# Adding a layer's last expert to the rows on chip instead of through its scatter

## The chip, the cores and the metric

One core of one Trainium2 chip runs the whole program. The metric is the device time of one execution in microseconds; the median of several runs is given for the kernel before. A profiled execution of the same kernel gives the trace from which all the rows below are taken. TensorE (PE) multiplies matrices into PSUM, VectorE (DVE) and ScalarE (ACT) work elementwise, GpSimd (POOL) does small statistics and issues the indirect transfers, and SyncE (SP) issues the weight loads. All transfers of all queues run on the same 16 DMA engines of the core.

## The reference

One step of a two-layer backbone on 640 token rows (512 latent, 128 context) of width 1024, in float32:

```
h  = rms(x, norm1_g) * (1 + sc1) + sh1
x  = x + g1 * mixers(h)              # four head groups, one input and one output projection
h2 = rms(x, norm2_g) * (1 + sc2) + sh2
x  = x + g2 * experts(h2)
```

The expert layer lets each of 16 experts choose tokens: 64 of the latent rows and 16 of the context rows with the highest router weight. It gathers these 80 rows, applies SwiGLU with three 1024x1024 matrices, scales by the router's weight and adds the result back to the rows:

```
xe  = h[idx];  hid = silu(xe @ wg) * (xe @ wu);  ye = (hid @ wd) * gate
out = zeros(n, d).at[idx].add(ye)
```

After the second layer each row gets a last RMS norm with `final_g`. The rows of one expert are distinct; a row can be chosen by several experts.

## The kernel before

The program is written engine by engine, with semaphores between the engines. The 640 rows are five tiles (t = 0 to 4) of 128 rows. Between the stages they live in device memory, in `x_rows`; the normalised rows from which the experts gather are in `xn_rows`.

**Weights.** SP streams every weight through `ring`, six slots of 2 MB (three matrices of two halves), in an order written out by hand. A slot's load waits for TensorE's last use of the slot (`slot_used`), so the stream runs ahead of TensorE as far as the slots allow. In the expert stage each of the 16 passes uses all six slots: gate, up, down. While the last pass of layer 0 runs, SP already issues layer 1's `w_in` (four halves) and the first `w_mod` (two halves) behind the last `exp_w_down`.

**One expert pass.** PE runs the gate columns (ACT applies Silu, L1051 and L1053), the up columns (DVE multiplies, L1397), turns the rows of the next expert (L738), runs the down columns (DVE copies, L1406 and L1408), and turns the result back (L775) into PSUM banks 4 and 5. DVE scales it into `yb` (L1410, signal `e_y`). POOL then issues the scatter with accumulation into `x_rows` (L1560), waits until it has landed (L1562) and only then counts `rows_added`, which DVE waits for before it overwrites the index (L1390). All four engines run the 16 passes of a layer as a counted loop (`Fori`).

**From layer 0 to layer 1.** ACT waits for the 16th scatter (L812), loads the five row tiles `xt[t]` (L814), and takes the sum of squares of each (L820). POOL turns a sum into a reciprocal root (L1444, L1445; `norm_stat`), DVE scales the tile (L1129, `normalise`), PE turns it (L443, `step_x`), ACT and DVE copy the two halves into `H` (L826, L1135). Two row tiles must be in `H` before the first input projection, step `("j", 0)` (L477 to L479), starts; it also needs all four halves of `w_in`. `ORDER` and `TAKE_ORDER` give the order of the steps of a layer: x turns a tile, j is the projection of a tile, q turns its queries and keys into `qkT` (L492), f is a projection of channels (L506).

**The end.** After layer 1 ACT waits for the last scatter, loads five tiles `xf[:, t, :]` (L1059), squares them (L1064); POOL takes the roots, DVE scales (L1419) and SP writes each tile out (L390).

TensorE's code has a padding of no-operations ahead of the loop of layer 1 (`LOOP_PAD = (0, 76)`).

Of the kernel before, what the change touches and what calls it, by code (L numbers as in the profile page):

```python
# [7 lines left out]
def backbone_step_kernel(nc, ins, outs):  # L8
# [8 lines left out]
    P = 128  # L17
    D = 1024
# [18 lines left out]
    with ctx:  # L37
# [20 lines left out]
        lamc = [cst[:, 1091 + 2 * l:1093 + 2 * l] for l in range(LAYERS)]  # L58
        scT = sb("scT", [P, KD, 32])
# [55 lines left out]
        xt = [poolD[:, 0:D], y[:, 0:D], arena[:, 16210:16210 + D], soft[:, 2176:2176 + D], arena[:, 13530:13530 + D]]  # L115
# [27 lines left out]
        early_rows = [gated[:, 256 * i:256 * i + 256] for i in range(3)]  # L143
        late_cols = gated[:, 768:784]
# [62 lines left out]
        fin_x = [sem(f"fin_x{t}") for t in range(NT)]  # L207
# [21 lines left out]
        FIRST = ((4, 5, 2), (22, 23, 21))  # L229
        FIRST_EXPERT = ((2, 0, 1), (0, 2, 1))  # L230
# [164 lines left out]
        def _(pe):  # L395
# [33 lines left out]
            for l in range(LAYERS):  # L429
# [34 lines left out]
                def step_j(l, t):  # L464
# [5 lines left out]
                    if t == 0:  # L470
                        for s in range(2):
                            pe.wait_ge(slot_ready[lo + s], 16 * (LOADS["in_lo", l][1] + 1))
                            pe.wait_ge(slot_ready[hi + s], 16 * (LOADS["in_hi", l][1] + 1))
# [310 lines left out]


        @block.scalar
        def _(act):
# [20 lines left out]
            for l in range(LAYERS):  # L808

                if l:  # L810
                    act.wait_ge(e_xe, 17 * l)
                    act.wait_ge(e_scat, 16 * EXPERTS * l)  # L812
                    for t in range(NT):
                        act.dma_start(xt[t], x_rows(l, t)).then_inc(x_loaded[t], 16)  # L814

                def squares(l, t):
                    act.wait_ge(x_loaded[t], 16 * (l + 1))
# [152 lines left out]
                for g in range(STEPS):  # L970
                    if g == NG:
                        wait_apart(act, gates_saved, 32 * l + 16)
                        for v in range(2):
                            act.dma_start(gb1[:, v, :], modg[l, 0, v:v + 1, :].to_broadcast([P, D]))\
                               .then_inc(g_loaded, 16)
                        for t in range(2):
# [70 lines left out]
                with act.Fori(0, EXPERTS) as e:  # L1047
# [9 lines left out]
            act.wait_ge(e_scat, 16 * EXPERTS * LAYERS)  # L1057
            for t in range(NT):
                act.dma_start(xf[:, t, :], x_dram[t * P:(t + 1) * P, :]).then_inc(fin_x[t], 16)  # L1059
            for t in range(NT):  # L1060
                act.wait_ge(fin_x[t], 16)
# [6 lines left out]
        def _(dve):  # L1068
# [41 lines left out]
            def shift_and_scale(l, n):  # L1110
# [4 lines left out]
                last.then_inc(mods_ready, 1)  # L1115

            for l in range(LAYERS):
# [256 lines left out]
                V.tensor_copy(idxT[0:CAP, EXPERTS:EXPERTS + 1], PS[0:CAP, 3, 0:1])  # L1374
                V.tensor_copy(gateT[0:CAP, 0:EXPERTS], PS[0:CAP, 3, 16:16 + EXPERTS])
# [10 lines left out]
                def expert(l, e):  # L1386
# [6 lines left out]
                    V.tensor_copy(idx_in[0:CAP, :], idxT[0:CAP, bass.ds(e + 1, 1)]).then_inc(e_idx, 1)  # L1393

# [18 lines left out]
                with dve.Fori(0, EXPERTS) as e:  # L1413
                    expert(l, e)

            dve.wait_ge(fin_g, 16)
            for t in range(NT):
                dve.wait_ge(fin_r, t + 1)
# [5 lines left out]
        def _(pool):  # L1424
# [26 lines left out]
            for l in range(LAYERS):  # L1451
# [102 lines left out]
                def expert(l, e):  # L1554
# [3 lines left out]
                    gather()  # L1558
                    reach(e_y, done + 1 + CREDIT)
# [5 lines left out]
                with pool.Fori(0, EXPERTS) as e:  # L1565
                    expert(l, e)

            for t in range(NT):
# [5 lines left out]
CONST_WORDS, PARAM_WORDS = 1095, 2048  # L1574
# [118 lines left out]
```

## Time and profile before

| | us |
|---|---|
| median of 3 runs | 2039.86 (2038.81 to 2039.9) |
| the profiled execution | 2038.71 |
| its span in the trace | 2036.9 |
| DVE has the last `yb` of layer 0 (start + duration of L1410) | 1014.41 |
| first product of the first input projection of layer 1 | 1038.40 |
| DVE has the last `yb` of layer 1 | 2012.94 |
| last scaling of a tile ends | 2033.89 |

The times inside are counted from the start of the span. PE is busy for 1726.2 us of it (85%), DVE 582.2, ACT 518.6, POOL 289.2. A busy share is an average over stages with different limits: in the two expert stages the DMA engines are busy without a break, in the mixer stages hardly at all.

### The profile page before, as it was taken

The page shows a single profiled execution, that of the slowest core. Times are in us where ns is not written, and L with a number is a line of the kernel's source. Part 1 is how long each engine was busy: PE and PEld are TensorE (multiplying, and loading weights), DVE is VectorE, ACT ScalarE, POOL GpSimd, SP SyncE. Part 2 cuts the span into 40 slices and gives each one's busy share as a digit, 9 for nine tenths or more (in the row PEclk, how much of TensorE's full clock was granted, in tenths as well). Part 3 has the DMA queues.
Part 4 walks back from the last instruction along what each step waited for, and adds up shares of the span by engine and source line. Part 5 has one row for each costly group of instructions (what it writes and reads, how often), then busy time and mean ns, then how long its engine had stood idle before and what let it go on. Part 6 is the DMA issues. An engine that isn't in the chain of part 4 may idle for free.

```text
span 2036.9 us, 65158 instructions
## 1 busy us (share of the span) xinstructions
PE 1726.2 (85%) x29816; PEld 1373.7 (67%) x29816; DVE 582.2 (29%) x971; ACT 518.6 (25%) x1286; POOL 289.2 (14%) x292
## 2 busy tenths in 40 slices
PE   4999889984999888888769968999379998989894
PEld 2555466453999888888735535655279998888884
DVE  2168466242111101011123774742501110101011
ACT  2122366111221212121221315641122121212212
POOL 1166200000000000000011680000000000000001
PEclk7999889986999999999979978999589999999997
DMA  9220911247999999999950228012369999999996
GB/s 391 105 83 0 364 59 43 83 171 256 376 388 392 395 389 400 389 400 390 400 200 1 83 92 329 2 63 93 117 243 381 395 393 388 400 388 399 388 396 257
DMA packets 136647, 533.77 MB, mean 262 GB/s; under 512 B 5888, under 2 KB 6976, under 8 KB 136320
## 3 DMA queue, kind: packets, MB, share of 16 engines
q1 hardware_dynamic: 121616, 482.53, 60.3%
q0 software_dynamic: 6336, 21.63, 4.5%
q10 hardware_dynamic: 8624, 28.61, 3.8%
q8 instruction: 51, 0.84, 0.2%
q14 instruction: 20, 0.16, 0.0%
HBM read 508.33 MB, written 24.41 MB: 262 GB/s over the span
## 4 chain that ended last, share of the span: by engine, by line
PE 44%; DMA 32%; SPq 9%; DVE 7%; issue 4%; ACT 2%; POOL 2%; ACTq 0%; POOLq 0%; DVEq 0%; PEldq 0%; PEld 0%
DMA ring<-in_exp_w_down 16%; PE PS L752 13%; SPq L345 9%; PE PS L672 7%; DMA ring<-in_exp_w_up 5%; PE PS L506 4%; DMA x_rows<-arena 4%; DMA arena<-xn_rows,arena 4%; DMA ring<-in_w_mod 3%; PE PS L565 3%; PE PS L582 2%; PE PS L477 2%; PE PS L478 2%; DVE arena L1201 1%; PE PS L411 1%
## 5 line engine op out<-in xcount | busy, mean ns | idle before, releaser
L752 PE MATMUL PS<-arena,ring 128*64 128x80 f32 x24576 | 898.2, 233 | 97.4 <-DMA ring<-in_exp_w_up 41.6
L752 PEld LDWEIGHTS PS<-arena,ring 128*64 128x64 f32 x24576 | 876.7, 137 | 121.3 <-DMA ring<-in_exp_w_up 48.4
L1039 ACT ACTIVATE arena<-PS,modB,modA 128x64 f32<-128x64 f32 (+1 forms) x544 | 153.5, 421 | 405.6 <-PE PS L738 405.6
L1560 POOL DMA_INDIRECT x_rows<-arena x32 | 45.7, 1429 | 756.6 <-DVE arena L1410 756.6
L672 PE MATMUL PS<-ring,H 128*128 128x512 f32 x320 | 139.2, 593 | 0.0
L1397 DVE TENSOR_TENSOR arena<-arena,PS 128x320 f32<-128x320 f32 x64 | 31.4, 490 | 326.1 <-PE PS L752 326.1
L672 PEld LDWEIGHTS PS<-ring,H 128*128 128x128 f32 x320 | 60.0, 190 | 71.9 <-issue 71.7
L506 PE MATMUL PS<-H,ring 128*128 128x512 f32 x192 | 104.6, 628 | 3.4 <-ACT H L826 3.4
L1051 ACT ACTIVATE arena<-PS 128x320 f32<-128x320 f32 x32 | 14.0, 438 | 346.0 <-PE PS L752 346.0
L1201 DVE SCALAR_TENSOR_TENSOR arena<-arena,par 128x655 f32<-128x655 f32 x72 | 99.0, 1375 | 2.2
L1268 DVE TENSOR_REDUCE stat<-PS 128x2 f32<-128x1280 f32 (+1 forms) x54 | 75.5, 1400 | 62.0 <-PE PS L552 53.5
L1515 POOL TENSOR_TENSOR arena<-arena 128x655 f32<-128x655 f32 x46 | 80.4, 1747 | 73.2 <-ACT arena L877 66.8
L411 PE MATMUL PS<-ring,scT 128*32 128x256 f32 x768 | 55.3, 446 | 41.3 <-DMA ring<-in_w_mod 33.4
L1444 POOL TENSOR_SCALAR stat<-stat 128x1 f32<-128x1 f32 (+2 forms) x45 | 13.6, 302 | 525.5 <-DVE stat L1297 257.3
L954 ACT ACTIVATE arena<-PS,stat 128x640 f32<-128x640 f32 (+1 forms) x120 | 83.8, 707 | 12.1 <-DVE stat L1268 12.1
L477 PE MATMUL PS<-ring,H 128*128 128x512 f32 x160 | 82.5, 597 | 1.4 <-issue 0.8
L1390 DVE COPY arena<-arena 80x1 f32 x32 | 4.8, 150 | 270.9 <-POOLq L1563 259.9
L478 PE MATMUL PS<-ring,H 128*128 128x512 f32 x160 | 81.7, 592 | 0.0
L1547 POOL DMA_INDIRECT arena<-xn_rows,arena x34 | 31.4, 923 | 325.8 <-DVE arena L1393 254.2
L565 PE MATMUL PS<-cst,arena 128*128 128x128 f32 x336 | 60.0, 303 | 17.7 <-ACT arena L961 11.0
L565 PEld LDWEIGHTS PS<-cst,arena 128*128 128x128 f32 x336 | 38.1, 148 | 52.3 <-issue 29.7
L507 PEld LDWEIGHTS PS<-H,ring 128*128 128x128 f32 x192 | 38.2, 199 | 49.5 <-issue 49.5
(191 smaller groups left out, 1733.9 us busy)
## 6 DMA issues: line engine op xcount, KB each, us to landing
ring<-in_exp_w_down SPq DMA_DIRECT2D x64, 2048.0 KB, 26.5
ring<-in_exp_w_gate SPq DMA_DIRECT2D x64, 2048.0 KB, 24.6
ring<-in_exp_w_up SPq DMA_DIRECT2D x64, 2048.0 KB, 25.0
ring<-in_w_mod SPq DMA_DIRECT2D x24, 2048.0 KB, 18.3
ring<-in_w_in SPq DMA_DIRECT2D x8, 2048.0 KB, 27.6
ring<-in_w_out SPq DMA_DIRECT2D x4, 2048.0 KB, 22.6
arena<-x_rows ACTq DMA_DIRECT2D x15, 512.0 KB, 6.7
x_rows<-arena ACTq DMA_DIRECT2D x10, 512.0 KB, 2.6
```

The costliest lines, as they stand in the source:

```text
L345: sp.dma_start(ring[:, s, :, :], src.rearrange("(k p) n -> p k n", p=P)).then_inc(slot_ready[s], 16)
L411: last = mm(PS[32 * q:32 * q + 32, bank, 0:256], scT[:, k, :], ring[:, 2 * m + h, kk, q * 256:(q + 1) * 256], start=(k == 0), stop=(k == K ...
L477: mm(PS[:, b0, :], lhs, ring[:, lo + s, kk, 0:512], start=(k == 0), stop=(k == KD - 1))
L478: mm(PS[:, b0 + 1, :], lhs, ring[:, hi + s, kk, 256:768], start=(k == 0), stop=(k == KD - 1))
L506: mm(PS[:, b0, :], lhs, H[:, k, 0:LAT], start=(k == 0), stop=(k == KD - 1))
L565: last = tr(T_BANK[:, i * P:(i + 1) * P], probs_at(*JOBS[j][:2])[:, c * P:(c + 1) * P], ident[:, :])
L672: last = mm(PS[:, 2 * (t % 2) + c, :], H[:, k, t * P:(t + 1) * P], ring[:, wout + k // 4, k % 4, c * 512:(c + 1) * 512], start=(k == 0), s ...
L752: last = mm(PS[r0:r0 + HD, b0 + j // 4, (j % 4) * CAP:(j % 4 + 1) * CAP], halves[:, s, k * 512 + (j % 4) * P + r0:k * 512 + (j % 4) * P + ...
L954: do(probs_at(g, a), scores_at(g, a), ACT.Exp, bias=stat[:, c:c + 1], accum_out=sum_slot(g, a)).then_inc(t_exp, 1)
L1039: last = do(xeT[:, jj, c0:c1], PS[:, 6 + part, j * CAP + c0:j * CAP + c1], ACT.Identity, bias=modB[:, 1, v, jj:jj + 1], scale=modA[:, 1, v ...
L1201: link(V.scalar_tensor_tensor(y3[:, i, :], u[:, i, k:k + OUTW], cwT[:, i, k:k + 1], y3[:, i, :], ALU.mult, ALU.add))
L1515: G.tensor_tensor(tapsum, tapsum, prod[(n - 1) % 4], ALU.add).then_inc(tap_added, 1)
```

## The change

The last pass of a layer is taken out of the loop on ACT, DVE and POOL (TensorE and SP keep their loops).

- ACT issues the loads of the five row tiles in the middle of the last pass, after its two Silu, when the 15th scatter has landed. In layer 1 they go into `xf`.
- DVE builds `picked` in the last pass: five pieces of 80 x 128, one at the place where an expert's row number meets a token's number. A constant of 128 more words (`steps`) is loaded for it.
- When `yb` is there, TensorE multiplies `picked` (turned) by `yb`: two products of 128 x 512 with a contraction of 80 for each of the five tiles, into banks 0, 2, 4, 6 and 2.
- DVE adds each product to its row tile (`add_last`), three before the first `normalise`, one between the first and the second, one behind the second; at the end three before the first scaling and one each before the next two.
- ACT's squares wait for these sums instead of for the loads.
- POOL, in the last pass of layer 0, waits for the five loads, then for `yb`, scatters as before (layer 1 reads `x_rows` again later) and waits for its landing. In layer 1 it leaves the scatter out.
- `xt[3]` and `xt[4]` move to the first words of the arena, where the turned queries and keys go, and steps x 3 and x 4 of layer 1 are put ahead of q 0.
- The first j step of layer 1 waits for all five sums.

```
@@ xt @@
-        xt = [poolD[:, 0:D], y[:, 0:D], arena[:, 16210:16210 + D], soft[:, 2176:2176 + D], arena[:, 13530:13530 + D]]
+        xt = [poolD[:, 0:D], y[:, 0:D], arena[:, 16210:16210 + D], arena[:, 0:D], arena[:, D:2 * D]]
@@ tensor, behind the loop of a layer @@
+                pe.wait_ge(e_y, EXPERTS * (l + 1) + CREDIT)
+                for t in range(NT):
+                    if t == 3:
+                        pe.wait_ge(e_xe, 17 * (l + 1))
+                    if t == 4:
+                        pe.wait_ge(rows_summed, NT * l + 2)
+                    for c in range(2):
+                        last = mm(PS[:, LAST_BANK[t] + c, :], picked[0:CAP, t * P:(t + 1) * P],
+                                  yb[0:CAP, c * 512:(c + 1) * 512], start=True, stop=True)
+                    last.then_inc(rows_mm, 1)
@@ scalar, start of layer 1 and the squares @@
                 if l:
                     act.wait_ge(e_xe, 17 * l)
-                    act.wait_ge(e_scat, 16 * EXPERTS * l)
-                    for t in range(NT):
-                        act.dma_start(xt[t], x_rows(l, t)).then_inc(x_loaded[t], 16)
 
                 def squares(l, t):
-                    act.wait_ge(x_loaded[t], 16 * (l + 1))
+                    if l:
+                        act.wait_ge(rows_summed, NT * (l - 1) + t + 1)
+                    else:
+                        act.wait_ge(x_loaded[t], 16)
@@ scalar, the last pass @@
                     do(sil[:, HALF:2 * HALF], PS[:, 1, 0:HALF], ACT.Silu).then_inc(e_sil, 1)
+                    if last:
+                        act.wait_ge(e_scat, 16 * done)
+                        for t in range(NT):
+                            act.dma_start(xt[t] if l + 1 < LAYERS else xf[:, t, :], x_dram[t * P:(t + 1) * P, :])\
+                                .then_inc(x_loaded[t], 16)
                     take_rows(l, e + 1)
@@ vector @@
+            def add_last(l, t):
+                dve.wait_ge(rows_mm, NT * l + t + 1)
+                dve.wait_ge(x_loaded[t], 16 * (l + 2))
+                dst = xt[t] if l + 1 < LAYERS else xf[:, t, :]
+                V.tensor_tensor(dst, dst, pair(LAST_BANK[t]), ALU.add).then_inc(rows_summed, 1)
...
+                if l:
+                    for t in range(3):
+                        add_last(l - 1, t)
                 normalise(l, 0)
+                if l:
+                    add_last(l - 1, 3)
                 normalise(l, 1)
+                if l:
+                    add_last(l - 1, 4)
...
+                    if last:
+                        for t in range(NT):
+                            V.tensor_scalar(picked[0:CAP, t * P:(t + 1) * P], steps[0:CAP, :], float(t * P),
+                                            idx_last[0:CAP, 0:1], ALU.add, ALU.is_equal)
...
+            for t in range(3):
+                add_last(LAYERS - 1, t)
             for t in range(NT):
+                if t in (1, 2):
+                    add_last(LAYERS - 1, t + 2)
                 dve.wait_ge(fin_r, t + 1)
@@ gpsimd, the last pass @@
                     gather()
+                    if last:
+                        for t in range(NT):
+                            reach(x_loaded[t], 16 * (l + 2))
+                        if l + 1 == LAYERS:
+                            return
                     reach(e_y, done + 1 + CREDIT)
@@ orders of layer 1 @@
-         (("x", 0), ("x", 1), ("j", 0), ("x", 2), ("j", 1), ("q", 0), ("x", 3), ("x", 4), ("f", 2), ...
+         (("x", 0), ("x", 1), ("j", 0), ("x", 2), ("j", 1), ("x", 3), ("x", 4), ("q", 0), ("f", 2), ...
```

## Rows read from the trace of the kernel before

**Rows 1.** Busy time by stretch: us, each engine, TensorE's granted clock, DMA share, GB/s.

```profile
560.00:1000.00 440.00, 400.74 (x10578) 384.63 (x10574) 48.83 (x108) 87.64 (x249) 31.24 (x27) 1.00 1.03 393
```

**Rows 2.** Timeline, last pass of layer 0: start, us, engine, line, [idle before <-releaser].

```profile
988.80 0.44 ACT L1053 ACTIVATE arena<-PS 128x320 f32<-128x320 f32 x1 [4.04 <-PE PS L752]
989.48 0.15 DVE L1390 COPY arena<-arena 80x1 f32 x1 [8.60 <-POOLq L1563]
...
1007.16 4.71 PE L752 MATMUL PS<-arena,ring 128*64 128x80 f32 x128 [0.40 <-DMA ring<-in_exp_w_down]
```

**Rows 3.** Chain of waits from the last `yb` of layer 0: start, us, what.

```profile
1013.13 1.29 DVE arena L1410
...
1015.24 7.59 DMA x_rows<-arena
```

**Rows 4.** Timeline, start of layer 1.

```profile
1029.62 1.06 ACT L820 ACTIVATE arena<-arena 128x1024 bf16<-128x1024 f32 x1 [24.40 <-DMA arena<-x_rows]
...
1030.97 0.19 POOL L1444 TENSOR_SCALAR stat<-stat 128x1 f32<-128x1 f32 x1 [14.31 <-ACT arena L820]
...
1031.95 0.75 DVE L1129 TENSOR_SCALAR arena<-arena,stat 128x1024 f32<-128x1024 f32 x1 [17.54 <-POOL stat L1445]
...
1036.67 1.94 PE L443 MATMUL PS<-cst,arena 128*128 128x128 f32 x8 [1.94 <-DVE H L1135]
...
1038.40 1.67 PE L477 MATMUL PS<-ring,H 128*128 128x512 f32 x2
```

**Rows 5.** DMA queues from 980 to 1045: packets, MB, share of 16 engines.

```profile
q10 hardware_dynamic: 720, 2.62, 10.1%
```

**Rows 6.** DMA queues from 1032 to 1036 (q1 is SP's, q10 is ACT's).

```profile
q1 hardware_dynamic: 212, 0.87, 53.5%
q10 hardware_dynamic: 209, 0.79, 49.3%
```

**Rows 7.** DMA issues from 1000 to 1001: KB each, us to landing.

```profile
ring<-in_w_in SPq DMA_DIRECT2D x1, 2048.0 KB, 30.8
```

**Rows 8.** Busy time by stretch, around falls and rises of TensorE's clock.

```profile
1010.00:1015.00 5.00, 3.06 (x62) 2.45 (x58) 1.77 (x2) 0.00 (x0) 0.00 (x0) 1.00 1.03 410
...
1016.00:1017.00 1.00, 0.00 (x0) 0.00 (x0) 0.00 (x0) 0.00 (x0) 0.66 (x1) 0.50 1.02 410
1079.00:1080.00 1.00, 0.74 (x7) 0.50 (x5) 0.22 (x1) 0.23 (x1) 0.10 (x2) 1.00 0.00 0
...
1086.00:1087.00 1.00, 1.00 (x3) 0.48 (x3) 0.96 (x2) 0.00 (x0) 1.00 (x2) 0.50 0.00 0
```

**Rows 9.** Timeline of PE, first pass of layer 1's experts.

```profile
1514.23 7.54 PE L752 MATMUL PS<-arena,ring 128*64 128x80 f32 x165 [4.78 <-issue]
```

**Rows 10.** Chain of waits, an output projection of one tile (16 products, two records each).

```profile
366.36 13.73 PE PS L672 x32
```

**Rows 11.** Groups of instructions of DVE by shape: count, busy, mean ns.

```profile
L1323 DVE TENSOR_TENSOR arena<-PS,arena 128x1024 f32<-128x1024 f32 x10 | 12.2, 1217 | 19.2 <-PE PS L672 19.2
```

**Rows 12.** Timeline, from the turned tiles of layer 1 to the f steps.

```profile
1074.30 0.93 PE L492 MATMUL PS<-cst,arena 128*128 128x128 f32 x7
1075.96 1.07 PE L443 MATMUL PS<-cst,arena 128*128 128x128 f32 x8 [0.74 <-ACT arena L845]
1078.67 1.06 PE L443 MATMUL PS<-cst,arena 128*128 128x128 f32 x8 [1.64 <-ACT H L826]
1081.50 2.05 PE L506 MATMUL PS<-H,ring 128*128 128x512 f32 x2 [1.77 <-ACT H L826]
```

**Rows 13.** Timeline, the end.

```profile
2011.66 1.28 DVE L1410 SCALAR_TENSOR_TENSOR arena<-PS,arena 80x1024 f32<-80x1024 f32 x1 [0.73 <-PE PS L775]
...
2022.18 1.06 ACT L1064 ACTIVATE arena<-arena 128x1024 bf16<-128x1024 f32 x1 [18.48 <-DMA arena<-x_rows]
...
2024.58 1.28 DVE L1419 SCALAR_TENSOR_TENSOR arena<-arena,stat 128x1024 f32<-128x1024 f32 x1 [11.64 <-POOL stat L1445]
...
2032.60 1.29 DVE L1419 SCALAR_TENSOR_TENSOR arena<-arena,stat 128x1024 f32<-128x1024 f32 x1 [0.81 <-POOL stat L1445]
```

More of the change, by code:

```diff
@@ L58, in backbone_step_kernel @@
         lamc = [cst[:, 1091 + 2 * l:1093 + 2 * l] for l in range(LAYERS)]
+        steps = cst[:, 1095:1095 + P]
         scT = sb("scT", [P, KD, 32])
@@ L143, in backbone_step_kernel @@
         early_rows = [gated[:, 256 * i:256 * i + 256] for i in range(3)]
+        idx_last = arena[:, 14389:14390]
+        picked = arena[:, 7680:7680 + TOK]
         late_cols = gated[:, 768:784]
@@ L206, in backbone_step_kernel @@
         e_y, e_scat, rows_added = sem("e_y"), sem("e_scat"), sem("rows_added")
-        fin_x = [sem(f"fin_x{t}") for t in range(NT)]
+        rows_mm, rows_summed = sem("rows_mm"), sem("rows_summed")
         fin_g, fin_ss, fin_r, fin_y = sem("fin_g"), sem("fin_ss"), sem("fin_r"), sem("fin_y")
@@ L1046, in _, with expert @@
                 take_rows(l, 0)
-                with act.Fori(0, EXPERTS) as e:
+                def expert(l, e, last=False):
                     done = l * EXPERTS + e
@@ L1053, in _ @@
                     do(sil[:, HALF:2 * HALF], PS[:, 1, 0:HALF], ACT.Silu).then_inc(e_sil, 1)
+                    if last:
[3 more added lines that the diff above has]
+                                .then_inc(x_loaded[t], 16)
                     take_rows(l, e + 1)
-            act.wait_ge(e_scat, 16 * EXPERTS * LAYERS)
+                with act.Fori(0, EXPERTS - 1) as e:
+                    expert(l, e)
+                expert(l, EXPERTS - 1, last=True)
             for t in range(NT):
-                act.dma_start(xf[:, t, :], x_dram[t * P:(t + 1) * P, :]).then_inc(fin_x[t], 16)
-            for t in range(NT):
-                act.wait_ge(fin_x[t], 16)
+                act.wait_ge(rows_summed, NT * (LAYERS - 1) + t + 1)
                 if t >= 1:
@@ L1384, in _, with expert @@
                 dve.wait_ge(g_loaded, 64 * (l + 1))
-                def expert(l, e):
+                def expert(l, e, last=False):
                     done = l * EXPERTS + e
@@ L1411, in expert @@
                                            ALU.mult, ALU.mult).then_inc(e_y, 1)
-                with dve.Fori(0, EXPERTS) as e:
+                with dve.Fori(0, EXPERTS - 1) as e:
                     expert(l, e)
+                expert(l, EXPERTS - 1, last=True)
             dve.wait_ge(fin_g, 16)
+            for t in range(3):
+                add_last(LAYERS - 1, t)
             for t in range(NT):
+                if t in (1, 2):
+                    add_last(LAYERS - 1, t + 2)
                 dve.wait_ge(fin_r, t + 1)
@@ L1552, in _, with expert @@
                 gather()
-                def expert(l, e):
+                def expert(l, e, last=False):
                     done = l * EXPERTS + e
@@ L1563, in expert @@
                     pool.sem_inc(rows_added, 1)
-                with pool.Fori(0, EXPERTS) as e:
+                with pool.Fori(0, EXPERTS - 1) as e:
                     expert(l, e)
+                expert(l, EXPERTS - 1, last=True)
             for t in range(NT):
@@ L1646, in packed @@
     cst = [*fixed, turned(a["c"]), turned(a["c_ctx"])]
-    cst += [turned(a[name][l]) for l in range(2) for name in vectors] + [spread(lam)]
+    cst += [turned(a[name][l]) for l in range(2) for name in vectors] + [spread(lam), spread(np.arange(128, dtype=np.float32))]
     par = []
```

6 lines of the change are left out of this document (5 added, 1 removed), and 4 rows, old and new, of tables (ORDER, TAKE_ORDER).

## The prediction

> **What bounds the kernel now.** I read the table of busy time by stretch first. In the passes of the experts the DMA engines are busy all the time (share 1.03, 393 GB/s) while PE works 400.7 of 440 us [rows 1]; the same holds for layer 1's passes. So this half of the time is bound by the stream of weights. The timeline of the last pass says it again at one place: the last half of `exp_w_down` is what PE waits for before its last 4.71 us of columns [rows 2]. Whatever is put into the transfers ahead of that half moves the end of the pass.
>
> Next the chain of waits behind the pass. In layer 0 `yb` is there at 1014.41; the scatter is issued at 1015.24 and takes 7.59 us to land [rows 3]; the loads of the rows follow, the first Square starts at 1029.62, the first `normalise` at 1031.95, and the first projection j 0 at 1038.40 [rows 4]. That is 24.0 us from `yb` to j 0. At the end it is 2012.94 to 2033.89 for the last scaling [rows 13], and 3.0 us more to the end of the span at 2036.9: again 24.0 us from `yb`.
>
> Last I looked at what the DMA engines do in that gap. They are not free: from 1010 to 1017 the share is 1.02 to 1.03 [rows 8], with layer 1's first weights. In layer 1's gap there is nothing else to carry.
>
> **The change, part by part.** Let T be the time at which `yb` is there.
>
> *The loads, moved into the pass.* They can start when the 15th scatter has landed and the two Silu are done, at about 989.4 [rows 2]. The five are 2.62 MB [rows 5]. While they ran in the old place, ACT's queue and SP's had nearly equal shares of the engines, 49% and 53% [rows 6]. At half of 0.41 MB/us they take some 13 us, with their start-up they have landed by 1006. All of it is then ahead of the last half of `exp_w_down`, which landed at 1007.1: it comes 2.62 / 0.41 = 6.4 us later, and T with it. The bounds are 0 (the transfer hides) and 6.6. I take 6.4, because the stream has no gap in which the rows could go. Both layers: **+12.8**.
>
> The Trainium skill bears on this. Its page "DMA: Bandwidth & Descriptors", section "Rules for kernel authors", advises to issue a DMA early and to wait late, so that the fixed setup hides. It also says that spreading transfers over the issuing engines gains no bandwidth. By the first rule alone this term would be nought, by the second it is the whole 6.4 us; rows 6 agree with the second.
>
> *The longer waits in the pass.* The second up half comes some 3 us later and the first down half 6.4 us later, so PE stands still for about 3.6 us and 4.2 us. Its clock was 1.00 until 1015 and 0.50 from 1016, with PE idle since 1013.1 [rows 8]: it falls in a gap of 3 us. A gap of 4.78 us in layer 1's first pass was followed by 165 records in 7.54 us [rows 9], where 128 take 4.71 [rows 2], so 6.07: 1.5 us lost. The wait for the last half (0.40 us) hides some of it. I take 1.1 per layer, bounds 0 and 2.5: **+2.2**.
>
> *Building `picked`.* Five small DVE operations behind the index copies at 989.5 [rows 2], far under 1 us each, and DVE has nothing until the up columns are done. Nothing on the path; if that cover failed it would be about 1 us.
>
> *Products and sums.* An output projection does 16 products of 128 x 512 in 13.73 us [rows 10], 0.86 each, so 1.72 per tile: tiles are ready at T+1.9, 3.6, 5.3, 7.1 and 8.8. I take full clock, since PE has worked until 1.3 us before T; at half speed they end at 17.4. An addition of 128 x 1024 from PSUM is 1.22 us [rows 11], so DVE has added three tiles at T+6.6. The contraction of 80 was not seen with 512 columns; I cost it as 128.
>
> *From `yb` to j 0.* Square of tile 0 can run at T+3.2, and its root would be there at T+5.6. But POOL is not free: in layer 0's last pass it issues the scatter at T+0.8 and waits 7.6 us for its landing [rows 3] before its first `norm_stat`. The engines are still full of weights, so the landing is no quicker. POOL begins at T+8.5; the root takes 0.95 us (1030.97 to 1031.95) [rows 4], so DVE scales tile 0 at T+9.5 to 10.3. Then in DVE's order: sum 3 to 11.5, `normalise` 1 to 12.25, sum 4 to 13.5, and only then its half of x 0, 1.36 us, to T+14.9. x 1 is queued behind that on PE. At half clock, as in the row (1.94 us) [rows 4], j 0 starts at T+16.9; at full clock at T+16.0. So 24.0 becomes 16.9: **-7.1**. If POOL were not held it would be about 3 us less. With the waits of 3.5 us in that stretch I expect the clock low when j 0 starts. Before, the 1.67 us of its first pair were low too [rows 4]; I take **+1.2** for a longer low stretch, bounds 0 and 2.5.
>
> *Does j 0 have its weights?* The fourth half of `w_in` landed at 1000.3 + 30.8 = 1031.1 [rows 7], when less than half of the rows' bytes had gone by. With all of them ahead it lands some 4 us later, at about 1035. j 0 would start at 1014.4 + 6.4 + 1.1 + 16.9 = 1038.8, so this is no bound, with 4 us to spare.
>
> *x 3 and x 4 ahead of q 0.* From the start of q 0 to the first f step it is 7.20 us: 0.93, then waits of 0.74, 1.64 and 1.77 between [rows 12]. After: x 3 at once, its copy (1.5 and some latency), x 4, its copy, q 0, then f with no wait: about 6.3. **-0.9**. PE is the bound until the POOL work behind it, so this is carried on. The clock fell here, from 1.00 at 1079 to 0.50, and was still 0.50 at 1086 [rows 8]; with an idle us less it may stay up, which is worth some 3 us. I leave it low, since two gaps of 1.6 us remain.
>
> *The end.* No scatter here. DVE: sums 0 to 2 to T+6.6, scaling 0 (1.28 us [rows 13]) to 7.9, sum 3 to 9.1, scaling 1 to 10.4, sum 4 to 11.6, scaling 2 to 12.9, then 14.3 and 15.6. Square 4 starts at T+11.7 and needs 2.4 us to the scaling, as for tile 0 (2022.18 to 2024.58) [rows 13], so it is not late. With 3.0 us behind it the end is at T+18.6 instead of T+24.0: **-5.4**.
>
> *The constants.* 64 KB more ahead of the first weights, **+0.2**.
>
> Sum: 12.8 + 2.2 - 7.1 + 1.2 - 0.9 - 5.4 + 0.2 = **+3.0 us**. Against the profiled execution's own time, 2038.71 (span 2036.9), that is 2041.7; its median of runs is 1.15 higher, 2039.86, so I forecast 2042.9, rounded **2043**. A measurement of this kernel can tell about 0.2%, 4.1 us, from no change.
>
> **The rivals.**
>
> *A. The loads hide.* If the rows' transfer costs the stream nothing, the 12.8 and the 2.2 fall away: 3.0 - 15.0 = -12.0, **2028**. For it: PE has a few us of slack in a pass. Against it: the DMA share of 1.03, and PE's waits for the halves, which are there with the stream alone. 0.10.
>
> *B. The clock stays up, or POOL is not in the way.* The transfers cost as forecast, but the f steps' low stretch goes (-3), the pass loses nothing (-2.2) and j 0 starts at full clock (-2.1): 3.0 - 7.3 = -4.3, **2035.5**. For it: the gaps are near the length that a clock survived (1.64 us). Against it: the gap at 1013 to 1016. 0.14 for the whole or enough of it to pass -4.1, and a like part of it is within my range.
>
> *C. The products run at half clock.* If the clock, low after the long waits, is still low at T, ten products take 17.2 us. At the end the fifth sum then is at T+18.6 and the end at 25.3, 6.7 us more; in layer 0 about 5 us more. 3.0 + 11.7 = +14.7, **2054.6**. It decides from the point where the low stretch outlasts the 9.4 us of down columns. Against it: the low stretches seen last 3 to 7 us [rows 8]. One layer of it gives +8 to +10. 0.10 for both or one.
>
> *D. The DMA terms come out larger.* The row loads share the engines worse than 1 to 1, the output tiles queue behind each other at the end, or the low clock costs 2.5 us a pass: +5 to +7, **2046**. 0.16.
>
> *E. TensorE's loop in layer 1 is placed badly.* The ten products put some 40 instructions ahead of a loop that has a padding of 76. Its first pass stands still for 4.78 us with nothing that the trace shows as the cause [rows 9], and later passes don't. If every pass had such a stop, each loses it less the 2.5 us by which the stream outlasts PE (440 - 400.7 over 13 passes is 3.0): 15 x 1.8 = +27, **2070**. The Trainium skill, "Runtime: NRT & Kernel Launch", section "Instruction fetch mechanics", says that a taken branch to code outside what is held stalls; by it a loop that no longer fits would do this in each pass. No row of before has such a pass behind the first. 0.03.
>
> **The numbers.** My forecast has 0.47. Faster by over 0.2%: A, and most of B, 0.20. Slower: C, D, E and what of the forecast's own spread lies over +4.1: 0.30. Within: 0.50. The forecast's own range is 2039 to 2046.5. For 8 in 10 it goes down to B and up to D and the first part of C: 2034 to 2049.
>
> **What would show it.** In layer 0's last pass the last wait of PE for `exp_w_down` should end at about 1013.5, not 1007.2, and `yb` be there at 1021 to 1022.5. POOL's first L1444 should follow the scatter's landing, 8.5 us behind `yb`, and j 0 start 16 to 17 us behind it. At the end `yb` at 2019 to 2021 (less what the middle gained), and the span's end 18.6 us behind it. The ten products should take 8.6 us. The prediction is wrong if the last down half comes less than 4 us later, if the product group takes 17 us, or if j 0's wait is for `w_in`.

## The result: 0.26% slower, and where the time went

| | us |
|---|---|
| before, median of 20 runs | 2038.19 (2034.55 to 2039.9) |
| after, median of 20 runs | 2043.01 (2039.25 to 2050.25) |
| ratio after / before | 1.0026, 95% interval 1.0018 to 1.0034 |
| profiled execution of after | 2043.94, its span 2042.0 |

The ratio is worth 5.3 us of 2038.2; the spans of the two profiled executions differ by 5.1 us. The kernel is slower by a little more than the 0.2% that can be told from no change.

I follow the after profile in the order of the forecast. First the timeline of layer 0's last pass (start, us, what; in brackets the idle time before and what ended it).

```profile
990.22 0.44 ACT L1070 ACTIVATE arena<-PS 128x320 f32<-128x320 f32 x1 [3.98 <-PE PS L757]
990.83 2.27 ACTq L1074 DMA_DIRECT2D arena<-x_rows  x5
991.07 1.06 DVE L1432 TENSOR_SCALAR arena<-cst,arena 80x128 f32<-80x128 f32 x5
...
1000.40 6.33 PE L757 MATMUL PS<-arena,ring 128*64 128x80 f32 x128 [3.85 <-DMA ring<-in_exp_w_up]
...
1009.88 4.70 PE L757 MATMUL PS<-arena,ring 128*64 128x80 f32 x128 [2.45 <-DMA ring<-in_exp_w_down]
...
1014.99 4.71 PE L757 MATMUL PS<-arena,ring 128*64 128x80 f32 x128 [0.40 <-DMA ring<-in_exp_w_down]
```

From the second Silu to the columns of the last down half it is 24.77 us, where before had 18.36 (988.80 to 1007.16) [rows 2]: 6.41 us more. In layer 1 it is 24.56 against 18.34. The chain of waits names the transfer that carries this, and behind it the new path to the next layer (start, us, what):

```profile
981.82 33.12 DMA ring<-in_exp_w_down
...
1020.97 1.29 DVE arena L1450
...
1023.07 7.62 DMA x_rows<-arena
...
1030.99 0.20 POOL stat L1489
```

The last down half takes 33.12 us from issue to landing, 26.70 before. The chain then goes through the scatter, as before [rows 3], although no row is loaded behind it now: POOL stands in the way. The same stretch as a timeline:

```profile
1022.31 8.86 PE L797 MATMUL PS<-arena 80*128 80x512 f32 x20 [1.37 <-DVE arena L1450]
...
1025.65 1.06 ACT L836 ACTIVATE arena<-arena 128x1024 bf16<-128x1024 f32 x1 [13.94 <-DVE arena L1143]
...
1030.99 0.19 POOL L1489 TENSOR_SCALAR stat<-stat 128x1 f32<-128x1 f32 x1 [6.50 <-DMA x_rows<-arena]
...
1031.97 0.75 DVE L1157 TENSOR_SCALAR arena<-arena,stat 128x1024 f32<-128x1024 f32 x1 [2.98 <-POOL stat L1490]
...
1034.43 1.22 DVE L1143 TENSOR_TENSOR arena<-arena,PS 128x1024 f32<-128x1024 f32 x1
...
1035.56 1.36 DVE L1163 TENSOR_SCALAR H<-PS,modA,modB 128x128 f32<-128x128 f32 x4
...
1037.07 1.94 PE L447 MATMUL PS<-cst,arena 128*128 128x128 f32 x8 [3.20 <-DVE H L1163]
...
1038.80 1.92 PE L482 MATMUL PS<-ring,H 128*128 128x512 f32 x2
```

`yb` is there at 1022.25. The first scaling follows 9.7 us later, the fifth sum stands ahead of x 0's half on DVE, and j 0 starts 16.55 us behind `yb`, where before took 24.0 [rows 3, 4]. So j 0 starts at 1038.80 against 1038.40: what this place saves, the pass had taken.

The turned tiles, the queries and the channels, in their new order (compare [rows 12]):

```profile
1075.88 1.04 PE L447 MATMUL PS<-cst,arena 128*128 128x128 f32 x8
1078.55 1.07 PE L447 MATMUL PS<-cst,arena 128*128 128x128 f32 x8 [1.64 <-ACT H L842]
1081.42 1.73 PE L497 MATMUL PS<-cst,arena 128*128 128x128 f32 x7 [1.80 <-ACT H L842]
1082.94 1.92 PE L511 MATMUL PS<-H,ring 128*128 128x512 f32 x2
```

From its first step to the first f it is 7.06 us, 7.20 before; q 0 and f run at half pace. At the end (compare [rows 13]):

```profile
2015.85 1.28 DVE L1450 SCALAR_TENSOR_TENSOR arena<-PS,arena 80x1024 f32<-80x1024 f32 x1 [0.73 <-PE PS L780]
...
2017.19 16.00 PE L797 MATMUL PS<-arena 80*128 80x512 f32 x20 [1.37 <-DVE arena L1450]
...
2033.23 1.22 DVE L1143 TENSOR_TENSOR arena<-arena,PS 128x1024 f32<-128x1024 f32 x1 [1.00 <-PE PS L797]
...
2037.65 1.28 DVE L1464 SCALAR_TENSOR_TENSOR arena<-arena,stat 128x1024 f32<-128x1024 f32 x1 [0.81 <-POOL stat L1490]
```

The ten products take 16.00 us here and 8.86 in layer 0, and the end comes 24.9 us behind `yb`, not 18.6. The table of busy time by stretch shows TensorE's clock in both places (after the stretch and its length: busy us of PE, PEld, DVE, ACT, POOL, then the granted clock, DMA share, GB/s):

```profile
1022.00:1031.00 9.00, 8.69 (x20) 3.71 (x20) 3.92 (x4) 2.30 (x4) 1.43 (x2) 1.00 1.03 373
...
1080.00:1082.00 2.00, 0.58 (x3) 0.61 (x4) 1.02 (x4) 1.16 (x4) 0.19 (x4) 0.50 0.00 0
...
2016.00:2018.00 2.00, 0.81 (x2) 0.49 (x3) 1.13 (x1) 0.00 (x0) 0.00 (x0) 1.00 0.00 0
2018.00:2025.00 7.00, 7.00 (x10) 2.76 (x9) 2.44 (x2) 1.91 (x3) 0.75 (x2) 0.55 0.00 0
2025.00:2033.00 8.00, 8.00 (x10) 2.66 (x8) 4.83 (x4) 2.69 (x6) 1.86 (x6) 0.50 0.16 67
```

The granted clock was 1.00 (2.4 GHz) through the columns of the down projection and through the gap in which PE waits 1.37 us for `yb`. It fell to 0.50 (1.2 GHz) between 2018.5 and 2019, about 1.5 us after the products had begun, and stayed there.

### The profile page after: what moved, and what is told of

It is laid out like the page before. It is cut to its first block, busy times and chain, and to the rows that moved or that the text cites. A ratio compares the mean times of both kernels' runs of the same rounds, so it can differ in the third digit from the quotient of the medians.

```text
span 2042.0 us, 65239 instructions
## 1 busy us (share of the span) xinstructions
PE 1755.9 (86%) x29856; PEld 1385.0 (68%) x29856; DVE 595.1 (29%) x993; ACT 516.2 (25%) x1284; POOL 286.0 (14%) x291
## 4 chain that ended last, share of the span: by engine, by line
PE 43%; DMA 32%; SPq 9%; DVE 8%; issue 4%; ACT 2%; POOL 2%; POOLq 0%; ACTq 0%; DVEq 0%; PEldq 0%; PEld 0%
DMA ring<-in_exp_w_down 16%; PE PS L757 13%; SPq L349 9%; PE PS L677 7%; DMA ring<-in_exp_w_up 6%; PE PS L511 4%; DMA arena<-xn_rows,arena 3%; DMA ring<-in_w_mod 3%; DMA x_rows<-arena 3%; PE PS L570 3%; PE PS L587 2%; DVE arena L1229 2%; PE PS L482 1%; PE PS L483 1%; PE PS L415 1%
## 5 line engine op out<-in xcount | busy, mean ns | idle before, releaser
L1489 POOL TENSOR_SCALAR stat<-stat 128x1 f32<-128x1 f32 (+2 forms) x45 | 12.6, 280 | 560.7 <-DVE stat L1332 262.3
L1426 DVE COPY arena<-arena 80x1 f32 (+1 forms) x32 | 4.8, 150 | 273.1 <-POOLq L1613 262.3
L570 PE MATMUL PS<-cst,arena 128*128 128x128 f32 x336 | 61.4, 308 | 17.8 <-ACT arena L977 11.0
L570 PEld LDWEIGHTS PS<-cst,arena 128*128 128x128 f32 x336 | 38.9, 151 | 53.7 <-issue 30.8
L415 PEld LDWEIGHTS PS<-ring,scT 128*32 128x32 f32 x768 | 27.9, 129 | 66.1 <-issue 35.1
```

The costliest lines, as they stand in the source:

```text
L415: last = mm(PS[32 * q:32 * q + 32, bank, 0:256], scT[:, k, :], ring[:, 2 * m + h, kk, q * 256:(q + 1) * 256], start=(k == 0), stop=(k == K ...
L570: last = tr(T_BANK[:, i * P:(i + 1) * P], probs_at(*JOBS[j][:2])[:, c * P:(c + 1) * P], ident[:, :])
```

## The experiments

Each was timed beside the kernel before on the same chip, whose median was 2037.95 for the first four, 2038.58 for the next four and 2037.58 for the last two. The theory at this point: the loads cost the stream their bytes, about 12.6 us in two passes; the gap ahead of the products lets the clock fall at the end; POOL's wait holds j 0. Rivals: the time comes from somewhere else in the pass (the long waits and their clock), or POOL's wait hides behind `w_in`.

**1. A part of the bytes.** Only 128 of the 1024 columns of each row are loaded; the kernel leaves the other seven eighths out.

```
-act.dma_start(xt[t] if l + 1 < LAYERS else xf[:, t, :], x_dram[t * P:(t + 1) * P, :])
+act.dma_start((xt[t] if l + 1 < LAYERS else xf[:, t, :])[:, 0:P], x_dram[t * P:(t + 1) * P, 0:P])
```

> The changed kernel, but each of the five row loads in a layer's last pass brings only 128 of the 1024 columns (the other columns keep what the buffer held, so rows leave with wrong values in 7 of 8 columns). The chains, waits and sums stay. Theory (the row loads push the last half of exp_w_down back by their bytes): 0.33 MB instead of 2.62 MB, so the wait from the last pass's second Silu to the start of the last down half falls from 24.8 and 24.6 us to about 19 us, 5.6 us less in each layer, and the time is some 11 us (9 to 14) below the changed kernel's, about 2031. Rival (the transfer hides in the stream, the loss lies in the products, sums and waits behind yb): the two waits keep their length and the time stays within 3 us of the changed kernel.

Measured: 2031.52 (2025.69 to 2035.0), ratio 0.9958 (0.9944 to 0.9973). From the second Silu to the last down half it is 19.43 us in layer 0 and 19.08 in layer 1: 5.34 and 5.48 less than in after, for 2.29 MB less each, so 0.42 to 0.43 MB/us. The number and the place of the transfers are unchanged; the bytes are what costs. By the ratios the kernel is 13.9 us below after, where some 11 (9 to 14) were expected; the two passes show 10.8 of it, and the rest is not explained.

**2. The same bytes, later.** ACT issues the loads when the last down half has landed.

```
                     do(sil[:, HALF:2 * HALF], PS[:, 1, 0:HALF], ACT.Silu).then_inc(e_sil, 1)
+                    take_rows(l, e + 1)
                     if last:
+                        act.wait_ge(slot_ready[5], 16 * (FIRST[l][2] + e + 1))
                         act.wait_ge(e_scat, 16 * done)
...
-                    take_rows(l, e + 1)
```

> The changed kernel, but ACT issues the five row loads when the last half of exp_w_down has landed, 7.3 us before yb, instead of 17 us earlier. Nothing else is moved. Theory (the only price of the loads is what they push back): the last down half comes 6.3 us earlier in both layers. At the end the rows land with idle DMA engines some 8 us after their issue, so they are in time: about 6.3 us less. In layer 0 they share with layer 1's w_in; the last tile lands 15 us after its issue, 8 us behind yb, just before its sum, but w_in is then complete only at about 1035, so the first projection gains at most 4 us. Together about 9 us below the changed kernel, near 2034. Rival (the loads were free inside the pass): now they are late, the sums wait for them, and the time is the same or a few us more.

```profile
989.05 0.44 ACT L1070 ACTIVATE arena<-PS 128x320 f32<-128x320 f32 x1 [3.98 <-PE PS L757]
...
1007.42 2.27 ACTq L1076 DMA_DIRECT2D arena<-x_rows  x5
1007.45 4.71 PE L757 MATMUL PS<-arena,ring 128*64 128x80 f32 x128 [0.41 <-DMA ring<-in_exp_w_down]
...
1025.78 1.42 POOL L1611 DMA_INDIRECT x_rows<-arena  x1 [34.01 <-DMA arena<-x_rows]
1033.69 0.19 POOL L1490 TENSOR_SCALAR stat<-stat 128x1 f32<-128x1 f32 x1 [6.49 <-DMA x_rows<-arena]
...
1034.67 0.75 DVE L1158 TENSOR_SCALAR arena<-arena,stat 128x1024 f32<-128x1024 f32 x1 [13.22 <-POOL stat L1491]
```

Measured: 2033.16 (2031.09 to 2041.54), ratio 0.9982 (0.9971 to 0.9993). The pass is back at 18.40 us, as before. In layer 0 the gain is spent again: the scatter may not start before the loads have read the rows, it starts 11 us behind `yb` (1014.71), and j 0 is at 1041.51, 26.8 us behind `yb` and 2.7 us later than in after, where a gain of up to 4 us was expected. In layer 1 nothing waits for the loads, but the products took 16.84 us in the profiled execution (2041.54), the longest of the twelve. Eight of the twelve runs lie at 2031.1 to 2034.4 and four at 2037.4 to 2041.5. That would fit products at full clock in the first and at half in the others, but only the one execution was seen. The total, 9.0 us below after by the ratios, is the one expected, though layer 0 gave nothing of it.

**3. POOL is freed.** POOL starts the norm statistics without waiting for the scatter to land; ACT, DVE and POOL wait for the landing at j 0.

```
                                             yb[0:CAP, :], None, compute_op=ALU.add).then_inc(e_scat, 16)
+                    if last:
+                        return
                     pool.wait_ge(e_scat, 16 * (done + 1))
...
                 def step_j(l, t):
+                    if l and t == 0:
+                        reach(e_scat, 16 * EXPERTS * l)
+                        pool.sem_inc(rows_added, 1)
```

> The changed kernel, but in layer 0's last pass POOL does not wait for the landing of its scatter before the norm statistics of layer 1; POOL, ACT and DVE wait for it only before the first projection's outputs are taken. Theory (POOL's wait for the landing holds the first normalise to 9.7 us behind yb): the first normalise comes at about 6.7 us behind yb, the first projection some 3 us earlier, unless w_in, complete at about 1035, is later: 2 to 3 us less time. Rival (DVE's row of sums and normalises is the bound anyway, and POOL's wait is covered by it): no change over 1 us.

```profile
1030.37 0.75 DVE L1159 TENSOR_SCALAR arena<-arena,stat 128x1024 f32<-128x1024 f32 x1
...
1035.46 1.06 PE L447 MATMUL PS<-cst,arena 128*128 128x128 f32 x8 [1.96 <-DVE H L1165]
...
1038.58 2.05 PE L482 MATMUL PS<-ring,H 128*128 128x512 f32 x2 [2.06 <-DMA ring<-in_w_in]
```

Measured: 2040.39 (2034.99 to 2045.8), ratio 1.0013 (1.0003 to 1.0023). The first scaling comes 6.7 us behind `yb` instead of 9.7: these are the 3 us that POOL's wait costs there. PE then waits 2.06 us for `w_in`, and j 0 starts 14.9 us behind `yb` instead of 16.55. Without the wait it would be 12.8: of 3.7 us that are freed, 2.06 go to `w_in`, which the forecast had 4 us ahead of need. Against after, the ratio is lower by 0.0013 or 2.6 us; this place shows 1.7 of it. Its profiled execution had the end's products at 8.86 us, and the end 18.9 us behind `yb`, with the 1.37 us gap there: this gap does not bring a fall of the clock in each execution.

**4. The gap filled.** Six products of 128 x 128 whose results nobody reads run while DVE makes `yb`.

```
+                for _ in range(6):
+                    mm(PS[:, 0, 0:P], ident[:, :], ident[:, :], start=True, stop=True)
                 pe.wait_ge(e_y, EXPERTS * (l + 1) + CREDIT)
```

> The changed kernel, but PE does six products of 128 x 128 into a free bank in its gap of 1.4 us before the ten products of the last expert, in both layers. Theory (the clock falls in some executions in or just behind this gap, as in the profiled one, where the ten products of layer 1 took 16.0 us instead of 8.9): with the gap filled the ten products take 8.9 us, those executions fall away, and the median is 2 to 4 us lower with a smaller spread. Rival (the fall comes from the longer waits of the last pass, some us earlier, and filling one gap is no help): products at 16 us in a layer as before, the spread 2039 to 2050 as before, median within 1 us.

```profile
2013.72 1.50 PE L791 MATMUL PS<-cst 128*128 128x128 f32 x12
2013.92 1.28 DVE L1452 SCALAR_TENSOR_TENSOR arena<-PS,arena 80x1024 f32<-80x1024 f32 x1 [0.73 <-PE PS L780]
...
2015.26 8.86 PE L799 MATMUL PS<-arena 80*128 80x512 f32 x20
```

Measured: 2038.1 (2035.05 to 2042.96), ratio 1.0001 (0.9992 to 1.0011), 0.0025 or 5.1 us below after, where 2 to 4 were expected. The profiled executions lie 7.9 us apart (spans 2034.1 and 2042.0), of which the end makes 6.0 (18.9 against 24.9 us behind `yb`). The second up half still came after about 4 us of waiting and its columns took 7.17 and 6.33 us, much as in after (6.33 and 7.54), so the long waits of the pass are not what slows the products. The other way round, layer 1's last pass in runs 1 and 2 had no wait over 1.9 us, all its columns took 4.7 us, and the products were slow all the same (15.49 and 16.84 us). Over all profiled executions of this study: without the filling the products at the end took 15.5 to 16.8 us in three of four and 8.86 in one, and those of layer 0, with the same gap, 8.86 in four of four; with it, 8.86 in all nine groups (six at the end, three in layer 0).

**5. All three together.** Late loads, the filling, and the scatter of layer 0 issued behind the first two norm statistics, in place of POOL's wait.

```
                 norm_stat(l, 1)
+                if l:
+                    for t in range(NT):
+                        reach(x_loaded[t], 16 * (l + 1))
+                    pool.indirect_dma_start(x_dram[:, :], bass.IndirectOffsetOnAxis(ap=idx_out[0:CAP, :], axis=0),
+                                            yb[0:CAP, :], None, compute_op=ALU.add).then_inc(e_scat, 16)
```

> The changed kernel with three edits: the row loads issued when the last half of exp_w_down has landed; POOL issues layer 0's last scatter behind the first two norm statistics of layer 1 and waits for it only before the first projection's outputs are taken; six products of 128 x 128 fill PE's gap ahead of the ten. Theory (late_rows lost its gain in layer 0 because POOL held the statistics until loads and scatter were through, 20 us behind yb, and at the end because the products ran at 1.2 GHz): yb at about 1014.7, first normalise about 7 us behind it, and the first projection starts when w_in is complete, at 1035 to 1036, 3 us earlier than in the kernel before; the end 18.9 us behind its yb instead of 24.0. Together 8 to 10 us less than before, 2029. Rival (something else in layer 0, such as the sums or the rows' late landing, holds the projection): first projection at 1038 or later, time 2033 or more.

```profile
1020.88 0.75 DVE L1162 TENSOR_SCALAR arena<-arena,stat 128x1024 f32<-128x1024 f32 x1
...
1035.32 2.04 PE L482 MATMUL PS<-ring,H 128*128 128x512 f32 x2 [6.30 <-DMA ring<-in_w_in]
```

Measured: 2031.33 (2028.71 to 2031.81), ratio 0.9962 (0.9949 to 0.9976), 7.7 us below before, at the edge of the 8 to 10 expected. The end is 18.9 us behind `yb`. In layer 0 the first scaling is 6.7 us behind `yb` (1014.2), but j 0 waits 6.30 us for `w_in` and starts 21.1 us behind `yb`, only 2.9 us less than before: the late rows are now ahead of the fourth half of `w_in`, which takes 34.3 us to land instead of 30.8 [rows 7].

**6. The new orders alone**, in the kernel before.

```
-         (("x", 0), ("x", 1), ("j", 0), ("x", 2), ("j", 1), ("q", 0), ("x", 3), ("x", 4), ("f", 2), ...
+         (("x", 0), ("x", 1), ("j", 0), ("x", 2), ("j", 1), ("x", 3), ("x", 4), ("q", 0), ("f", 2), ...
```

> The kernel before with nothing but the new orders of layer 1 (x 3 and x 4 ahead of q 0). Forecast of the prediction: 0.9 us less, the f steps starting 6.3 us behind j 1 instead of 7.2. Theory: within 1 us of the kernel before, since the distance was 7.1 us in the changed kernel. Rival (the order brought the 2 us by which the changed kernel's expert stage of layer 1 started earlier than its first projection allows): 2 to 3 us less.

```profile
1075.74 1.04 PE L443 MATMUL PS<-cst,arena 128*128 128x128 f32 x8
1078.42 1.06 PE L443 MATMUL PS<-cst,arena 128*128 128x128 f32 x8 [1.64 <-ACT H L826]
1081.28 0.96 PE L492 MATMUL PS<-cst,arena 128*128 128x128 f32 x7 [1.80 <-ACT H L826]
1082.08 1.02 PE L506 MATMUL PS<-H,ring 128*128 128x512 f32 x2
```

Measured: 2034.78 (2032.57 to 2039.02), ratio 0.998 (0.9971 to 0.9989): 4.1 us faster, more than the theory (within 1 us) and its rival (2 to 3 us) allow. Here it is 6.34 us to the first f, the 6.3 of the forecast, and the clock stayed at 1.00. The waits, 1.64 and 1.80, are those of after, where it fell. In the nine profiled executions with the new order it was up at f in three (6.33 or 6.34 us to f) and down in six (7.06). In those with the old order (before, 7 and 8) it was down each time. The forecast's -0.9 is what this order gives at full clock without counting the f steps. From j 0 to the first product of layer 1's experts it is 442.1 to 442.9 us in the three executions whose clock was up at f, and 443.5 to 446.0 in the nine others.

The clock is not the whole of it. Between the profiles of before and of run 6 that stretch differs by 1.4 us, and the first pass of layer 1's experts behind it by 4.5: from its first product to its `yb` it takes 42.39 us in before and 37.91 in run 6. TensorE stands still in it without a cause that the trace shows, 7.03 us in all in before and 4.43 in run 6; the longest of these stops is 4.78 us in before [rows 9] and 2.32 us in run 6:

```profile
1510.30 4.71 PE L752 MATMUL PS<-arena,ring 128*64 128x80 f32 x128 [2.32 <-issue]
```

Why the pass is shorter with the new order, and whether it is so in each execution, no run shows. So the 4.1 us of this run are measured, and their cause stays open.

**7 and 8. The end of layer 1 alone, late and early.** Layer 0 and the orders as before, the filling in both; the loads behind the last down half (7), or in the middle of the pass as in the change (8). The lines are the edit that makes 8 out of 7:

```
                     do(sil[:, HALF:2 * HALF], PS[:, 1, 0:HALF], ACT.Silu).then_inc(e_sil, 1)
-                    take_rows(l, e + 1)
                     if last:
-                        act.wait_ge(slot_ready[5], 16 * (FIRST[l][2] + e + 1))
                         act.wait_ge(e_scat, 16 * done)
...
+                    take_rows(l, e + 1)
```

> The kernel before with the change in layer 1's last pass and the end alone (layer 0's boundary and both orders as before), with the row loads issued when the last half of exp_w_down has landed and with PE's gap filled. Theory: yb where it was before (2013), the span's end 18.9 us behind it instead of 24.0: 5 us less, 2033. Rival (the gain needs the loads to be through much earlier): sums that wait for loads, 1 to 3 us less gain.

> The same as the kernel with the change at the end alone and PE's gap filled, but with the row loads where the change put them, in the middle of the last pass. Theory (2.62 MB ahead of the last down half cost 6.2 to 6.4 us): yb 6.2 us later, the end 18.9 us behind it: about 1 us more than the kernel before, 2039, and 6.2 us more than the one with late loads. Rival (early loads are free): equal to the one with late loads.

The late one, then the early one:

```profile
1989.96 0.44 ACT L1073 ACTIVATE arena<-PS 128x320 f32<-128x320 f32 x1 [3.98 <-PE PS L756]
...
2008.30 4.71 PE L756 MATMUL PS<-arena,ring 128*64 128x80 f32 x128 [0.35 <-DMA ring<-in_exp_w_down]
```

```profile
1986.57 0.44 ACT L1073 ACTIVATE arena<-PS 128x320 f32<-128x320 f32 x1 [3.98 <-PE PS L756]
...
1996.96 7.21 PE L756 MATMUL PS<-arena,ring 128*64 128x80 f32 x128 [4.14 <-DMA ring<-in_exp_w_up]
...
2011.22 4.71 PE L756 MATMUL PS<-arena,ring 128*64 128x80 f32 x128 [0.37 <-DMA ring<-in_exp_w_down]
```

Measured: late 2032.43 (2029.32 to 2036.64), ratio 0.9966 (0.9952 to 0.9979); early 2040.16 (2038.22 to 2042.99), ratio 1.0012 (1.0003 to 1.0021). From the second Silu to the last down half it is 18.34 us with the loads behind that half and 24.65 with them ahead of it, and with it the kernel gains 6.9 us (5 were expected) or loses 2.4 (1 was expected). The ratios lie 9.4 us apart, the medians 7.7, the trace shows 6.3 of it; from j 0 to the pass their profiles go the other way (950.1 and 945.4 us), so the remaining 3.1 us are not explained.

**9 and 10. Do the gains add?** The late end with the new orders (the edit of 6 in the kernel of 7), and the kernel of 5 once more beside it.

> The change at the end of layer 1 alone, with the loads of the rows behind the last down half and the six extra products, and the new orders of operations of layer 1 (x3 and x4 ahead of q0, the late a, b and f). If the two gains add, it is the kernel before less the 4.1 us of the run with the new orders alone and less the 7.0 us of the run with the late end alone: about 2027.5 us, ratio 0.9945. Rival: the gain of the new orders lies in how one execution falls (the clock at x3, x4 and q0), not in the order, and does not add: then 2031.5 us, ratio 0.9965, as the late end alone. The profile would show the columns at x3 to f: one of some 1.0 us for each 128-column product if the clock stayed up, 1.9 us if not.

> The version with late loads in both layers, the scatter issued behind the first two norm statistics and the six extra products, once more beside the run above. It has the end and the orders of that kernel, and in addition the products on chip at the end of layer 0. If layer 0's part is held by the landing of w_in and worth up to 3 us, it is 1 to 3 us below the run above; if layer 0's part costs more than it gives, it lies above it. Its own earlier ratio was 0.9962.

Measured: run 9 2029.26 (2026.74 to 2031.46), ratio 0.996 (0.9946 to 0.9973), and run 10 2030.02 (2024.18 to 2031.88), ratio 0.9953 (0.9939 to 0.9966). The sum of 6 and 7 would be 0.9946, at the edge of run 9's interval, and 7 alone, 0.9966, lies well within it: the runs do not say how far the gains add. In the profile of run 9 the clock stayed up at f (6.34 us), in that of run 10 it did not (7.06). No gain of layer 0's part of the change can be told: with it 0.9953 and 0.9962 (runs 10 and 5), without it 0.996 (run 9). Runs 5, 9 and 10 are faster than both kernels, by 8 to 10 us against before and 13 to 15 against after.

## Why the prediction was right

By time it was right, and by mechanism in its largest terms, the bytes in the pass and the path from `yb` to j 0. The hit on the median (2043 against 2043.01) is luck. The forecast stood at +3.0 us on a before of 2039.86; the change is +5.3 on a before of 2038.19 over 20 runs, so two errors of about 2 us cancelled. Counted as a change, the +5.3 us fall among the slower outcomes (over +4.1 us), to which the prediction gave 0.30, and not among those within 4.1 us, to which it gave 0.50. One of its own signs of being wrong also nearly came true: the ten products were not to take 17 us, and at the end of the profiled execution they took 16.00.

| step | forecast | profiled execution |
|---|---|---|
| loads moved into the two passes | +12.8 | +6.41 +6.22 = +12.6 |
| longer waits and low clock in the pass | +2.2 | 0 |
| `yb` to j 0 | -7.1 | 16.55 - 24.0 = -7.4 |
| low clock behind j 0 | +1.2 | +1.2 (j 0 to x 2, 19.0 against 17.8) |
| x 3 and x 4 ahead of q 0 | -0.9 | 7.06 - 7.20 = -0.1 |
| the end | -5.4 | 24.9 - 24.0 = +0.9 |
| all up to layer 0's last pass (forecast: the constants) | +0.2 | 990.22 - 988.80 = +1.4 |
| rest between x 2 and layer 1's last pass | 0 | -3.5 |
| sum | +3.0 | +5.1 |

**The loads.** The stream pays for every byte put ahead of its last half. Runs 1, 2, 7 and 8 show it from four sides, and rival A, hidden loads, falls. The Trainium skill, "DMA: Bandwidth & Descriptors", section "Rules for kernel authors", says that transfers from different engines interleave on the same 16 DMA engines and gain no bandwidth; 0.42 to 0.43 MB/us in run 1 agree. The same section advises to issue early and wait late because the fixed setup cost then overlaps. That does not make the whole term nought, as the prediction read it, for it says nothing of the bytes: issued early they cost 6.3 us in run 8 against run 7.

**The low clock in the pass.** The fall came as forecast: the second up half's columns took 6.33 and 7.54 us instead of 4.71. But the down halves were later still (after that PE still waits 2.45 and 0.98 us for the first of them, of the 4.2 forecast), so what the slow columns lost was covered by a wait that would have been there anyway. The forecast charged it on top of the bytes: this step was wrong, by 2.2 us.

**`yb` to j 0.** It went step by step as worked out: the scatter's landing (7.62 us), the root, the scaling at 9.7 (9.5 forecast), the fifth sum ahead of x 0's half, the turned tile at half clock. The statement that `w_in` has 4 us to spare was too generous: its fourth half, issued between 1006 and 1007, took 30.1 us, so it landed at about 1036.9, some 2 us ahead of j 0, where about 1035 was forecast. In after it bound nothing, but the j 0 of run 3 met it.

**The end.** With products at full clock it is 18.9 us (runs 3 to 5), with 18.6 forecast, so the step was sized right; rival C was right on what happens when the clock is low (24.9 against its 25.3). It was wrong on the cause, and so on its condition: it looked for a low stretch that outlasts the down columns, but the clock was at 1.00 until the products had begun. The chance of 0.10 looks too small: at the end the slow products came in three of the four executions seen without the filling. They didn't come in layer 0.

**The order.** 6.3 us at full clock was exact; at half clock it is 7.06. Run 6 by itself gained 4.1 us where 0.9 was forecast. The forecast had named some 3 us for a clock that stays up and had left them out; but in the profile of run 6, whose clock stayed up, most of the difference lies in the first pass of the experts. Rival B, the clock up and POOL out of the way, did not come in after: q 0 and f ran at half clock and POOL held the first scaling.

**What cancelled.** The end cost 6.3 us more than forecast in this execution; 2.2 of the pass and 3.5 of the middle stood against it. The 3.5 us have a place, though no cause: the first pass of layer 1's experts takes 42.39 us in before and 38.26 in after, where TensorE's stops without a cause in the trace add up to 3.98 us instead of 7.03:

```profile
1499.26 4.71 PE L757 MATMUL PS<-arena,ring 128*64 128x80 f32 x128 [0.47 <-issue]
...
1505.73 1.91 PE L757 MATMUL PS<-arena,ring 128*64 128x80 f32 x47 [1.76 <-issue]
...
1511.73 4.70 PE L757 MATMUL PS<-arena,ring 128*64 128x80 f32 x128 [0.53 <-issue]
1517.65 2.19 PE L757 MATMUL PS<-arena,ring 128*64 128x80 f32 x57 [1.22 <-issue]
```

Over all twelve profiles this pass takes 37.1 to 42.4 us, and before is the longest. From j 0 to layer 1's second Silu they lie between 942.1 and 950.1 us, over kernels that differ little in that stretch. The +1.4 us up to layer 0's last pass is no price of the constants either: its second Silu comes at 986.1 to 991.9 us, and at 988.62 and 991.88 in the two profiles of one kernel (runs 5 and 10). No run times the constants alone. Rival E, TensorE's loop badly placed, did not come: from 1515 to 1980, where only the last of the stops above lies, PE was busy for 425.24 of 465 us, with the DMA share at 1.03. The prediction gave the slack for it as 2.5 us a pass and then worked with 3.0, which changes nothing here.

## What to carry to other kernels

In these expert passes, whose DMA share is 1.0, transfers moved ahead of the last byte that the path needs cost their bytes over the bandwidth (6.2 to 6.4 us for 2.62 MB), however idle their issuer. Ask whether they can go behind that byte: at the end of layer 1 this left the gain of the new end whole (run 7, 6.9 us faster than before), while in layer 0 the late rows then pushed back `w_in`, the next thing that the path needs. Moving a wait is only worth what the next one leaves: the layer change had POOL's wait for a scatter, and 1.7 us behind it the landing of `w_in`. Where TensorE waits a microsecond or two ahead of a stretch that sets the end, a few products that nobody reads can be worth as much as the change itself (5.1 us here for 1.50 us of them in each layer). And a difference of two profiles is not yet a gain: two kernels that differ in the order of a few steps also differed by 4.5 us in a pass that neither had touched.

## What the runs showed of the hardware

- At the end the granted clock fell from 1.00 to 0.50 with PE working again, some 1.5 us after an idle gap of 1.37 us. Ahead of q 0 it fell at about 1080, within the second of two gaps of 1.64 and 1.80 us. The same gaps let it stand in other executions, and the gap of 1.37 us in layer 0 brought no fall in any of four.
- A product of 128 x 512 with a contraction of 80 takes 0.86 us at full clock (ten in 8.86 with the last one's end), as one with 128 does [rows 10], and about 1.7 at half clock.
- A scatter of 80 rows lands 7.6 us after its issue (7.59 before, 7.62 after) with the DMA engines saturated. What it cost was not POOL's time, of which there was plenty, but its place in POOL's order: 3 us at the first scaling, 1.7 us of them at j 0.
- TensorE stands still in the first pass of layer 1's experts without a cause in the trace, for 7.03 us in all in before, 4.43 in run 6 and 3.98 in after.
